# Moving norm stores to GpSimd and reordering group norms in a hybrid decoder layer

### Which function is being tuned?

```python
def layer(x, c):            # x (8, 4096, 1024) f32, D_FF = 2816
    sh1, sc1, g1, sh2, sc2, g2, sh3, sc3, g3 = split(silu(c) @ ada_w + ada_b, 9)
    h = rmsnorm(x, norm1_g) * (1 + sc1) + sh1
    x = x + 0.5 * g1 * ((silu(h @ w1_gate) * (h @ w1_up)) @ w1_down)
    h = rmsnorm(x, norm2_g) * (1 + sc2) + sh2
    q, k, v, f_logit, gate_b, gate_c, xc = split(h @ w_in)   # 8 heads of 64; 512 conv channels
    F = cumsum(log_sigmoid(f_logit + forget_bias))
    att = softmax(q @ k.T / 8 + F[t] - F[s], causal) @ v     # per head
    cv = gate_b * short_conv(gate_c * xc, conv_w)            # 3 taps
    y = rmsnorm_per_group_of_64(concat(att, cv), group_norm_g)
    x = x + g2 * (y @ w_out)
    h = rmsnorm(x, norm3_g) * (1 + sc3) + sh3
    x = x + 0.5 * g3 * ((silu(h @ w2_gate) * (h @ w2_up)) @ w2_down)
    return rmsnorm(x, final_g)
```

### What does the change do?

Norm 2's stores move from ScalarE's queue to GpSimd's, between the weight conversions. In block 0 the scores use two pairs of banks, as in the late blocks, with the scores of step s+1 ahead of the product of step s; its attention squares move from ScalarE to VectorE. For the later blocks, the log of a group norm and the exponential behind it are taken in neighbouring steps, and the second pair of convolution groups comes later. The out-projection runs 7 of the 8 matmuls of its first four groups ahead of the matmul that needs the last pair of heads.

```diff
             def gn_conv(i, n):
                 pe.wait_ge(a_gcs, 4 * i + n + 1)
-                ps = open_group(("gc", i, n), a_gcl, 4 * i + n + 1, n % 2 if i <= EARLY else 2 * (n % 2))
+                ps = open_group(("gc", i, n), a_gcl, 4 * i + n + 1, n % 2 if 1 <= i <= EARLY else 2 * (n % 2))
...
-                    t = tile_no[0] % 2 if i > EARLY else 0
+                    t = 0 if 1 <= i <= EARLY else tile_no[0] % 2
...
-                    if s + 1 < len(steps) and i > EARLY:
+                    if s + 1 < len(steps) and not 1 <= i <= EARLY:
                         qk(s + 1)
                     fill(total * (2 * s + 1) // (2 * len(steps)), (i, s))
-                    if s + 1 < len(steps) and i <= EARLY:
+                    if s + 1 < len(steps) and 1 <= i <= EARLY:
                         qk(s + 1)
...
-                    if s == 3 or (s == 5 and i > 0):
-                        gn_conv(i, s - 3)
-                        gn_conv(i, s - 2)
-                        if i == 0:
-                            gn_conv(i, 2)
-                            gn_conv(i, 3)
+                    if s == 3:
+                        gn_conv(i, 0)
+                        gn_conv(i, 1)
+                    if s == (3 if i == 0 else 6):
+                        gn_conv(i, 2)
+                        gn_conv(i, 3)
...
             def out_proj(i):
-                for dc in range(8):
+                def part(dc, n0, n1):
                     wname = ("o", i, dc // 2)
                     wv = unit(wname)[:, 0:2048].rearrange("p (k f) -> p k f", k=8)
-                    ps = open_group(("out", i, dc), v_out, 8 * i + dc + 1)
-                    for n_, kc in enumerate((4, 5, 6, 7, 0, 1, 2, 3)):
-
-                        pe.wait_ge(v_yT, 12 * i + (kc - 3 if kc >= 4 else 4 + 2 * kc + 2))
+                    if n0 == 0:
+                        open_group(("out", i, dc), v_out, 8 * i + dc + 1)
+                    ps = G.tile(("out", i, dc))
+                    for n_ in range(n0, n1):
+                        kc = KORDER[n_]
+                        pe.wait_ge(v_yT, 12 * i + YT_AT[kc])
                         mm = e.matmul(...)
...
+                for dc in range(8):
+
+                    if dc == 0:
+                        for d in range(4):
+                            part(d, 0, NLATE)
+                    part(dc, NLATE if dc < 4 else 0, 8)
...
-                    if i > 1 and 8 <= fc <= 11:
-                        store_h2(i - 1, 2 * fc - 16)
-                        store_h2(i - 1, 2 * fc - 15)
...
                     if s == 4:
-                        gc_rstd(i, 0)
+                        gc_ln(i, 0)
+                    if s == (4 if i == 0 else 5):
+                        gc_exp(i, 0)
                         gc_square(i, 2)
                         gc_square(i, 3)
-                    if s == (4 if i == 0 else 6):
-                        gc_rstd(i, 2)
+                    if s == (4 if i == 0 else 7):
+                        gc_ln(i, 2)
+                    if s == (4 if i == 0 else 8):
+                        gc_exp(i, 2)
...
                     if s >= nkb and s % nkb == 3:
                         gn_ln(i, s // nkb - 1)
+                    if s >= nkb and s % nkb == (3 if i == 0 else 4):
+                        gn_exp(i, s // nkb - 1)
...
+            def ga_square0(pr):
+
+                dve.wait_ge(pe_done, G.end[("ga", 0, pr - 1)] if pr > 0 else G.end[("gc", 0, 3)])
+                for half, np_ in ((0, 65), (1, 128)):
+                    dve.wait_ge(v_po, 2 * pr + half + 1)
+                    e.tensor_tensor(osq[half][0:np_, :], osb[half][0:np_, :], osb[half][0:np_, :],
+                                    ALU.mult).then_inc(v_gsq, 1)
...
+            def store_h2(i):
+                for dc in range(8):
+                    gp.wait_ge(a_h2, 8 * (i - 1) + dc + 1)
+                    e.dma_start(out=hm_d[i][:, dc * TB:(dc + 1) * TB], in_=sq[dc][:]).then_inc(d_hms[dc], 16)
+
+            stored = 1
             for c, (name, out_ap, in_ap) in enumerate(todo):
 
                 t = 2 * NFC + 128 * c // len(todo)
+                while stored < NB - 1 and t >= NFC * (stored + 1) + 9:
+                    store_h2(stored)
+                    stored += 1
                 gp.wait_ge(pe_done, G.end[("u1", t // NFC, t % NFC)])
                 conv(name, out_ap, in_ap)
```

More of the change, by code:

```diff
@@ L228, in build_program @@
         v_yT, v_k, v_z, v_v, v_cum, v_g = sem("v_yT"), sem("v_k"), sem("v_z"), sem("v_v"), sem("v_cum"), sem("v_g")
-        v_bias, v_po, v_out, v_f = sem("v_bias"), sem("v_po"), sem("v_out"), sem("v_f")
+        v_bias, v_po, v_out, v_f, v_gsq = sem("v_bias"), sem("v_po"), sem("v_out"), sem("v_f"), sem("v_gsq")
         G = Banks(pbanks)
@@ L284, in build_program @@
                         LOAD_AT.setdefault(later(i_, t_, 1), []).append(k_ // 2 + 2)
+        KORDER = (4, 5, 6, 7, 0, 1, 2, 3)
+        YT_AT = [6, 8, 10, 12, 1, 2, 3, 4]
+        NLATE = 7
         NORMS = norms_in_order()
@@ L456, in attention @@
                 nkb = nkb_of(i)
-                rings = [FRING4 if i <= EARLY else FRING]
+                rings = [FRING4 if 1 <= i <= EARLY else FRING]
                 fgen = ffn2(i - 1, rings) if i > 0 else iter(())
@@ L510, in gn_att @@
                 def gn_att(pr):
-                    pe.wait_ge(a_gsq, 8 * i + 2 * pr + 2)
-                    t = tile_no[0] % 2 if i > EARLY else 0
+                    if i == 0:
+                        pe.wait_ge(v_gsq, 2 * pr + 2)
+                    else:
+                        pe.wait_ge(a_gsq, 8 * (i - 1) + 2 * pr + 2)
+                    t = 0 if 1 <= i <= EARLY else tile_no[0] % 2
                     tile_no[0] += 1
@@ L548, in out_proj @@
             def out_proj(i):
-                for dc in range(8):
+                def part(dc, n0, n1):
                     wname = ("o", i, dc // 2)
                     wv = unit(wname)[:, 0:2048].rearrange("p (k f) -> p k f", k=8)
-                    ps = open_group(("out", i, dc), v_out, 8 * i + dc + 1)
-                    for n_, kc in enumerate((4, 5, 6, 7, 0, 1, 2, 3)):
-                        pe.wait_ge(v_yT, 12 * i + (kc - 3 if kc >= 4 else 4 + 2 * kc + 2))
+                    if n0 == 0:
[4 more added lines that the diff above has]
+                        pe.wait_ge(v_yT, 12 * i + YT_AT[kc])
                         mm = e.matmul(ps[:], wv[:, kc, (dc % 2) * 128:(dc % 2 + 1) * 128], yT[:, kc, :],
                                       start=(n_ == 0), stop=(n_ == 7))
-                    close_group(mm, ("out", i, dc))
-                    unit_used(wname, ("out", i, dc))
+                    if n1 == 8:
+                        close_group(mm, ("out", i, dc))
+                        unit_used(wname, ("out", i, dc))
+                for dc in range(8):
[3 more added lines that the diff above has]
+                    part(dc, NLATE if dc < 4 else 0, 8)
                     if dc == 2 and 0 < i < NB - 1:
@@ L649, in h2 @@
                              scale=1.0).then_inc(a_h2, 1)
[L651 to L654, removed]
             def h3(i, dc):
@@ L699, in gc_square, with gc_ln @@
                 e.activation(sq[n % 2][:], gsrc[n][:], AF.Square).then_inc(a_gcs, 1)
-            def gc_rstd(i, n0):
+            def gc_ln(i, n0):
                 if i == 0:
@@ L710, in gc_rstd, with gc_exp @@
                     e.activation(gcr[n][:], ps[:], AF.Ln, bias=EPS, scale=1.0).then_inc(a_gcl, 1)
+            def gc_exp(i, n0):
                 for n in range(n0, n0 + 2):
@@ L719, in gn_ln, with gn_exp @@
                 e.activation(gnr[:], ps[:], AF.Ln, bias=0.0, scale=1.0).then_inc(a_gln, 1)
+            def gn_exp(i, pr):
+                k = 4 * i + pr
                 act.wait_ge(a_gln, k + 1)
@@ L782, in ga_square @@
             def ga_square(i, pr):
+                if i == 0:
+                    return
                 act.wait_ge(v_po, 8 * i + 2 * pr + 2)
@@ L826, in attention @@
                 gn_ln(i, 3)
+                gn_exp(i, 3)
             def out_proj(i):
@@ L1098, in po_copy @@
                 if pr > 0:
-                    dve.wait_ge(a_gsq, 8 * i + 2 * pr)
+                    if i == 0:
+                        dve.wait_ge(v_gsq, 2 * pr)
+                    else:
+                        dve.wait_ge(a_gsq, 8 * (i - 1) + 2 * pr)
                     dve.wait_ge(v_yT, 12 * i + 4 + 2 * pr)
@@ L1124, in attention @@
                         po_copy(i, s // nkb - 1)
+                        if i == 0:
+                            ga_square0(s // nkb - 1)
                     ffn2_part((i, s))
[L1126 to L1132, removed]
+                    if s == (4 if i == 0 else 5):
+                        gc_scale(i, 0)
+                        gc_scale(i, 1)
+                    if s == (4 if i == 0 else 8):
+                        gc_scale(i, 2)
+                        gc_scale(i, 3)
+                    if s >= nkb and s % nkb == (3 if i == 0 else 4):
```

(8 more changed lines are left out.)

### What does the profiler show before the change?

One profiled execution on the slowest core, in us unless ns is written; L12 is line 12 of the kernel. 1 busy time (PEld: TensorE's weight loads), 2 busy tenths in 40 slices (PEclk: granted clock), 3 DMA queues, 4 the chain that ended last, 5 costly groups with the idle time before them and its releaser, 6 DMA issues.

```text
span 3144.8 us, 42584 instructions; the slowest of 8 cores (3133.8 to 3144.8 us)
## 1 busy us (share of the span) xinstructions
PE 2890.4 (92%) x13572; PEld 1250.7 (40%) x13840; DVE 1124.0 (36%) x1832; ACT 1542.7 (49%) x2539; POOL 67.7 (2%) x146
## 2 busy tenths in 40 slices
PE   4899998999989969999998998998999999999997
PEld 2344443444434424443343343334334333433343
DVE  4234233433432434343343243234224322521243
ACT  2022342332322445446546646655774777588631
POOL 2000000000000000000000000000000000000000
PEclk9999999999999969999999999999999999999998
DMA  8983865746646424353353353235225322512253
GB/s 211 222 224 95 191 131 141 191 115 174 153 115 162 133 86 141 112 184 126 97 186 104 99 157 129 86 103 175 75 83 178 101 74 71 191 53 70 82 178 109
DMA packets 114163, 417.19 MB, mean 133 GB/s; under 512 B 13536, under 2 KB 19680, under 8 KB 108384
## 3 DMA queue, kind: packets, MB, share of 16 engines
q1 hardware_dynamic: 86976, 300.13, 31.2%
q0 software_dynamic: 13152, 82.86, 12.7%
q10 hardware_dynamic: 13824, 31.46, 3.3%
HBM read 410.75 MB, written 72.37 MB: 154 GB/s over the span
## 4 chain that ended last, share of the span: by engine, by line
PE 82%; ACT 7%; issue 5%; DVE 3%; DMA 2%; ACTq 1%; another core or an unknown queue 0%; DVEq 0%; SPq 0%; POOL 0%; POOLq 0%
PE pb L343 17%; PE pb L436 17%; PE pb L361 10%; PE pb L448 9%; PE pb L505 7%; PE pb L483 5%; PE pb L419 5%; PE pb L396 3%; PE pb L556 3%; ACT pt L806 2%; PE pb L384 2%; PE pb L330 2%; ACTq L654 1%; DVE mod_acc L889 1%; PE pb L489 1%
## 5 line engine op out<-in xcount | busy, mean ns | idle before, releaser
L806 ACT ACTIVATE pt<-pb,biasT 128x512 bf16<-128x512 f32 (+3 forms) x1152 | 685.0, 649 | 316.3 <-PE pb L483 200.8
L436 PE MATMUL pb<-hF,wsl 128*128 128x512 bf16 x2751 | 720.2, 382 | 10.8 <-DVE sg L1079 5.7
L436 PEld LDWEIGHTS pb<-hF,wsl 128*128 128x128 bf16 x2816 | 259.0, 98 | 326.9 <-issue 65.7
L674 ACT ACTIVATE sl<-pb 128x512 bf16<-128x512 f32 x176 | 104.9, 596 | 571.0 <-PE pb L343 520.1
L361 PE MATMUL pb<-actT,wd 128*128 128x512 bf16 x1378 | 318.1, 389 | 36.6 <-DVE actT L961 32.8
L505 PE MATMUL pb<-pt,Vc 128*128 128x512 bf16 (+3 forms) x1120 | 327.7, 368 | 25.2 <-ACT pt L806 13.7
L448 PE MATMUL pb<-actT,wsl 128*128 128x512 bf16 x1371 | 338.4, 379 | 2.5 <-issue 0.6
L343 PE MATMUL pb<-hT,W1g 128*128 128x512 bf16 x1380 | 333.1, 381 | 7.2 <-ACT hT L638 3.8
L1079 DVE SCALAR_TENSOR_TENSOR sg<-th,pb 128x512 bf16<-128x512 f32 x176 | 121.1, 688 | 605.3 <-ACT th L775 536.7
L343 PE MATMUL pb<-hT,W1u 128*128 128x512 bf16 x1378 | 333.3, 382 | 4.4 <-DMA W1u<-w1u 2.6
L483 PE MATMUL pb<-qT,KT 64*128 64x512 bf16 (+3 forms) x1152 | 217.1, 373 | 71.5 <-ACT pt L806 26.8
(11 more groups left out here) (126 smaller groups left out, 2141.9 us busy)
## 6 DMA issues: line engine op xcount, KB each, us to landing
wsl<-sin SPq DMA_DIRECT2D x88, 512.0 KB, 4.8
wsl<-s2g SPq DMA_DIRECT2D x88, 512.0 KB, 3.7
wsl<-s2u SPq DMA_DIRECT2D x88, 512.0 KB, 3.6
ada_late<-ada ACTq DMA_DIRECT2D x48, 512.0 KB, 7.0
wsl<-s2d SPq DMA_DIRECT2D x64, 384.0 KB, 3.1
wd<-s1d SPq DMA_DIRECT2D x56, 384.0 KB, 20.7
wsl<-s2d SPq DMA_DIRECT2D x64, 320.0 KB, 2.8
wd<-s1d SPq DMA_DIRECT2D x56, 320.0 KB, 3.3
```

The costliest lines, as they stand in the source:

```text
L436: mm = e.matmul(ps[:], wv[:, kc, (fc % 2) * 128:(fc % 2 + 1) * 128], hF[:, kc, :], start=(kc == 0), stop=(kc == 7))
L806: e.activation(pt[(2 * s + half) % 6][:, n0:TB], ps[:, n0:TB], AF.Exp, bias=biasT[:, kb, h:h + 1], scale=0.125).then_inc(a_p, 1)
```

### How long did it take before?

| what | before |
|---|---|
| median of 3 runs | 3154.84 us (3146.51 to 3594.89) |
| profiled execution: time | 3146.32 us |
| profiled execution: span of the slowest core | 3144.8 us |
| TensorE matmul busy | 2890.4 us (92%) |
| ScalarE busy | 1542.7 us (49%) |
| VectorE busy | 1124.0 us (36%) |
| GpSimd busy | 67.7 us (2%) |
| granted TensorE clock, 1120 to 1140 us | 0.54 |
| granted TensorE clock, 1140 to 1160 us | 0.50 |

### What happened to the run time?

New time over old: 0.9857, so faster.

The kernel after takes 3103.85 us (median of 4 runs, 3103.17 to 3105.28) against 3150.68 us before (median of 4 runs, 3145.47 to 3594.89). The ratio is 0.9857, with a 95% interval of 0.9837 to 0.9878: about 1.4% faster. In some executions the cores of one die run several per cent longer at a lower granted clock; the ratios leave these out, the median before does not (without its run of 3594.89 us the runs before average 3148.94 us, and the gain is 45 us), and of the kernel with the stores alone moved only cores 0 to 3, on the undisturbed die, are read. The prediction was 3104 us, so the total is right; whether its terms were is another question.

What follows compares the result with a forecast made beforehand. TensorE, busy 92% of the span, was taken to bound the kernel, so only its waits could be won: 22 + 15 + 10 = 47 us of about 3150, giving 3104 us, range 3080 to 3135 us.

Steps and rivals of the forecast that it cites:

- 22 us for the stores: First feed-forward stage: norm 2's stores moved to GpSimd cut TensorE's 32.8 us wait for VectorE's last products; 22 us.
- 15 us for block 0's attention: Block 0's attention, 46.6 us: a second pair of banks lets scores run ahead, squares leave ScalarE; 15 us.
- part of the wait stays: First feed-forward stage: VectorE still has to form the last product, so 22 us of 32.8 us are counted.
- ScalarE's exponentials, logs and their round trips stay, as an estimate 30 us of the 46.6: Block 0's attention: this ScalarE work was held to remain, 30 us of 46.6 us, leaving a counted gain of 15 us.
- TensorE stay at low clock: Block 0's attention: the 15 us gain was counted with TensorE still at low clock.
- The third term: Group norms and out-projection: waits of 7.3 us for the last scaled head and 19.9 us for logs; 5 + 5 us.
- four opened out-projection groups: Out-projection: they cover nearly all of the 7.3 us wait for the last scaled head; 5 us.
- the later logs: Group norms: they cover a part of TensorE's 19.9 us of waits for the group norm's log; 5 us.
- The feared slower end: GpSimd's stores queue behind weight conversions, norm 1's squares wait in six blocks, about 8 us each; about 3180 us.

### Why the prediction came out right

**The total was right by luck: its errors cancelled.** The prediction summed 22 us for the stores, 15 us for block 0's attention and 10 us for the group norms and the out-projection, 47 us. The measured median fell from 3150.68 to 3103.85 us, 47 us (ratio 0.9857, 0.9837 to 0.9878). In the traces the span of the mean core fell by 50.9 us: 30.5 us in the first feed-forward stage, 5.5 us in block 0's attention, 0.9 us in its out-projection, 8.8 us in all later blocks up to the last out-projection, 4.5 us at the very end, and 0.7 us in the stretches ahead of the first stage and of block 0's attention.

**The main cause is where ScalarE issued norm 2's stores, and the prediction had it.** ScalarE's program had the stores between the SiLUs of the first feed-forward stage. On the slowest core two store issues, 4.89 us together, stood ahead of a SiLU whose result the next down-projection needs, and TensorE stood 6.05 us for it; over the stage TensorE's wait for those products was 30.1 us (mean of the cores) and is 6.8 us now. Three kernels show it. With the stores alone moved to GpSimd, all else as before, the ratio to the kernel before is 0.9879 (0.9850 to 0.9907). With only the stores put back, the kernel takes 3133.74 us, 30 us more than the 3103.85 us. And with the stores left on ScalarE but issued together behind the last SiLU of the half, the ratio is 0.9916 (0.9887 to 0.9945) and the first stage takes 986.5 us against 1013.1 us before and 982.6 us after. So the first stage's gain needs no other engine; it needs that nothing urgent stands behind the issue.

The Trainium skill, in "DMA: Bandwidth & Descriptors", section "Issuing engines are not separate DMA queues", says that issuing from several engines saves only the issuing sequencer's time, and calls that usually small beside the transfer. The first half agrees with the first stage here: moving the issues behind the urgent work saved nearly as much as another engine did. The second half holds for most stores of the kernel before (median issue 0.40 us, landing 10.0 us), but the gain lies in the few long ones, of up to 4.66 us.

**The size of that term was too small, 22 us for 30.5 us.** The step that fell short is "Moved to GpSimd ... they leave the chain; part of the wait stays ... I count 22 us": as a count of waiting it was good (23.3 us), but it left out the clock. Behind that wait of 6.05 us the granted clock was 0.50, the 1.2 GHz level; 4 us held 12 matmuls at 0.56 and 20 at 1.00. Without these waits the stage's matmuls are busy 959.9 us in place of 967.3 us, 7.4 us less (mean of the cores whose records are complete), with the granted clock at 0.99 in place of 0.97 (core 3). With the stores alone moved they are busy 959.9 us too, and with the stores put back 967.7 us, so this part follows the stores as well. The Trainium skill, in "TensorE: Matmul & The Clock Gate", section "Part 1: The HAM clock gate", describes such a gate between 1.2 and 2.4 GHz that follows how busy TensorE is; the rows agree, as the fall comes behind the idle stretch and the rise once the matmuls run again.

**Block 0's attention was over-sized, 15 us for 5.5 us.** The step that failed is the estimate that "ScalarE's exponentials, logs and their round trips stay, as an estimate 30 us of the 46.6". The stretch stays at 41.1 us. The 30 us are about what ScalarE was busy in the stretch (30.06 us on the slowest core), one engine's work, whereas the pairs of heads hang together through buffers: a pair's scaled output must be done before the next pair is copied into the same buffer, and in the kernel after TensorE waited up to 2.8 us a pair until that copy had freed the output's PSUM bank. So 3.5 of the 5.5 us were won ahead of the mean over the first pair's squares, and only 2.0 us in the three turns from pair to pair behind it (means of the cores). With output banks that alternate between pairs, the stretch fell to 37.7 us and the turn between the second and the third pair from 8.80 to 6.78 us. Undoing all of block 0's part brought back 46.3 us; moving only the squares back to ScalarE changed nothing (41.3 us). So the scores' second pair of banks, with the scores taken ahead, gave the 5 us, and the squares on VectorE gave none. The prediction also had TensorE stay at low clock here; the granted clock rose from 0.54 to between 0.62 and 0.74 from core to core, but the two cores at 0.62 took 41.2 and 41.3 us and the three at 0.71 took 41.2 to 41.4 us, so between these the clock does not set the time (the one core at 0.74 took 39.7 us).

**The third term was right in sum, wrong in its halves.** It gave 5 us to the four opened out-projection groups and 5 us to the later logs. The out-projection's wait for the last scaled head, 7.3 us, has gone entirely. The waits for the group norm's log went from 19.9 to 18.2 us (mean of the cores), and those 1.7 us are block 0's (1.9 to 0.1 us); the waits on the convolution groups' logs went from 22.0 to 23.6 us. Taking the exponential a step later leaves the log where it was, and it is the log that frees the bank that TensorE waits for. The 8.8 us of the later blocks belong to this part of the change: with block 0 as before the stretch stays at 1791.1 us, with the stores put back at 1789.8 us (1790.7 us after, 1799.5 us before). TensorE's idle time in it fell by 9.1 us, of which 7.0 us are the out-projection's wait; the opened groups and the later logs were not run apart from each other.

**The feared slower end did not come.** The prediction's strongest counter-case was that GpSimd's stores would queue behind its weight conversions and hold norm 1's squares, for about 3180 us. Its own terms, six times 8 us on top of the forecast of 3104 us, give 3152 us, or 3174 us if the stores' 22 us are lost as well. On the slowest core of each kernel the stores landed in 7.1 us (median, 13.0 us at most) from GpSimd, against 10.0 us from ScalarE, and ScalarE shows no wait for their landing.

**4.5 us were not in the prediction at all.** The stretch from the last out-projection matmul to the end is 157.2 us before and 152.7 us after. It follows the stores and nothing else of the change: 152.8 us with the stores alone moved, 157.2 us with the stores put back, and 157.2 us with the stores later on ScalarE. The traces show where it lies: GpSimd's last instruction, a drain behind the output's transfers, takes 10.02 us in the kernels with the stores on ScalarE and 3.74 us in those with them on GpSimd, while the issues ahead of it end 1.7 us later. Why the drain is shorter is open.

### What carries over to other kernels?

A DMA issue is an instruction of the engine that issues it: look at what stands behind it in that engine's program before choosing the engine, and place it behind the urgent work or on an idle queue; the transfer's own speed mattered less here (landing in 15.3 us in place of 10.0 us cost the first stage nothing that shows). When a wait of TensorE is to be removed, count what the clock gives back behind it too. Where work of several engines goes in a ring over single buffers, size the gain by the ring's period, from one event to the same event of the next turn, and not by the work of its busiest engine.

### What was not expected of the hardware?

**The length of an issue.** On the slowest core of the kernel before, the same store of 128 KB took ScalarE's queue from 0.33 to 4.66 us to issue (median 0.40 us); on GpSimd it took 0.54 to 0.59 us each time. What stretches the long ones was not tried.

**The end of the span.** With the stores on GpSimd the span ends about 6.5 us after GpSimd's last issue of an output transfer, otherwise about 12.7 us after it. The last rows of the two timelines (start us, us), and GpSimd's drain at the program's end in the view of its line (duration ns min/median/max, first and last start us), before (span 3144.8 us) and then after (span 3102.5 us):

```profile
3126.91 5.17 POOL L1394 DMA_DIRECT2D outc<-xb  x8 [89.38 <-DVE xb L993]
```

```profile
L1398 POOLq DRAIN  x1: 10024/10024/10024, 3134.5 to 3134.5; - x1
```

```profile
3093.85 2.13 POOL L1444 DMA_DIRECT2D outc<-xb  x4 [2.15 <-DVE xb L1018]
```

```profile
L1448 POOLq DRAIN  x1: 3736/3736/3736, 3098.5 to 3098.5; - x1
```

Before, the last issue ends at 3132.08 us and its data land about 3 us after the issue; then the drain runs from 3134.5 us for 10.02 us, to within 0.3 us of the span's end. After, the issues come with a gap of about 2 us in their middle, the last one ends at 3095.98 us, and the drain takes 3.74 us. The drain is 10.02 us on every core of the three kernels with the stores on ScalarE, and 3.74 us on every core of the five with the stores on GpSimd; there the stretch from the last out-projection matmul to the end is 157.2 us, and here 152.6 to 152.8 us. No run isolates what the drain waits for.
